# Prompt attentions of a streaming encoder layer: 128-row scores, transposed probabilities, query tiles from last to first

## The chip, the cores and the metric

One core of a Trainium2 chip runs the whole layer in one launch. Five engines work beside each other, each with its own stream of instructions executed in order, joined by semaphores: TensorE (PE in the profile; its weight loads PEld), VectorE (DVE), ScalarE (ACT), GpSimd (POOL) and SyncE (SP, which here only issues DMAs). The metric is the device time of one execution in microseconds; lower is better.

## The reference

One encoder layer for a prompt of 512 tokens and for 8 decode streams of 16 new tokens each with 256 past ones; D_MODEL is 1024, all in fp32. What matters here are the three attentions of the prompt:

```python
# forgetting attention ("fox"), 8 heads x 64, causal
s = einsum('bqhd,bkhd->bhqk', qb, k) * scale + cq[..., None] - ck[..., None, :]
p = softmax(where(kpos <= qpos, s, -inf));  out = einsum('bhqk,bkhd->bqhd', p, v)
# differential attention ("diff"), 4 heads of 2 components x 64, v 128 wide, mask by blocks of 64
s = einsum('bqhcd,bkhcd->bhcqk', qb, k) * scale
p = softmax(where(kpos // 64 <= qpos // 64, s, -inf))
a = p[:, :, 0] - lam * p[:, :, 1];           out = einsum('bhqk,bkhe->bqhe', a, v)
# cross attention to 256 memory tokens ("mem"), 4 heads x 256, no mask
p = softmax(einsum('bqhd,bkhd->bhqk', qb, k) * scale);  out = einsum('bhqk,bkhd->bqhd', p, v)
```

cq and ck are running sums of the log of the forget gates. Around them lie RMS norms, the projections to q, k, v and gates, an output projection, and at the end a mixture of 32 experts (top 1 of 4 groups, top 2 of 8 experts in it) whose weights are read from HBM. All new keys, values and gates are outputs too.

## The kernel before

The kernel is a row of stages, each an `nc.Block()` in which every engine gets its program; a block ends when all engines are through. In order: norm, `project_block` for fox (TensorE from 23.3 us), `prompt_attention` "fp" (135.9 to 220.7), `decode_attention` "fd" (to 277.1); the same three for diff, "dp" from 377.4 to 447.1 and "dd" to 486.7; output projection and residual; memory keys and values, `query_block`, `prompt_attention` "mp" (698.3 to 738.8) and "md" (to 797); residual, router; the experts, which read 96 chunks of 2 MB.

Weights and caches come in numbered chunks through a ring of six 2 MB slots; `load_chunks` issues a range of them on SP, and each stage gets a `chunk_range` so that they are in flight ahead of use. In the projections fp32 products are made of three products of rounded parts: ACT makes the high part (L207), DVE subtracts for the low one (L212), TensorE multiplies (L233 to L235).

`prompt_attention` goes over units (query tile of 128, head, component). TensorE runs `ahead` pairs in front with the scores; DVE takes the row maximum and scales it; ACT does exp with a row sum; DVE makes the reciprocal and writes it onto a diagonal, `dg` (L931); TensorE multiplies the probabilities by it, which turns and normalizes them at once (L817), for diff with both components accumulated; ACT copies the turned tile out (L899); TensorE multiplies it with the values (L835 for two fox heads, L853 for diff and mem). For mem, turning is a transpose and the output is normalized afterwards and turned by `out_turn`. Each fox score tile is three products: the mask (identity times mask, L791), q and k of 64 rows (L793), and four rows with the running sums in high and low parts, RL and RR (L798). The last query tile, with 512 columns, comes last.

`warm_up` runs square fp32 products of the identity (L251), two instructions each: nine at the start of a block, 36 at the end of a projection, 40 or 20 at the end of a decode.

In the fox projection GpSimd fills RL and RR with ones first (L402, L407), and `Gates` makes the running sums on DVE and moves them into RL and RR with eight DMAs of GpSimd. In the fox decode the bias of each stream is made by two products, one of 80 rows (L1122) and one of 64 rows with a tile of ones (L1124). In the diff prompt SP issues a fill of 10 MB of zeros (`blank`) after its chunks; the block waits for it.

Of the kernel before, what the change touches and what calls it, by code (L numbers as in the profile page):

```python
# [23 lines left out]
P = 128  # L24
# [50 lines left out]
def build(nc, a):  # L75
# [37 lines left out]
    with top:  # L113
# [221 lines left out]

        class Gates:
# [3 lines left out]
            def __init__(self, c, nT, nH, RL, RR, CT, L2, bias_l, room):  # L340
                self.nH = nH
                self.wh = dual(c, "wffh", [P, KT, FH])
                self.nT, self.RL, self.RR, self.CT, self.L2, self.bias_l = nT, RL, RR, CT, L2, bias_l
# [7 lines left out]

                self.high = (room[0:FH, 2 * NTOK + 2 * SEQ:2 * NTOK + 3 * SEQ], self.e[:, 0:SEQ])
# [3 lines left out]
                self.cn = sb(c, "gcn", [NB * FH, TD])  # L356
                (self.weights_in, self.cache_in, self.set, self.z_done, self.z_read, self.exp_done, self.lf_done, self.sums_done,
                 self.cache_turned, self.cache_read, self.new_in, self.chained, self.act_chained, self.rows_in,
                 self.lf_turned, self.lfN_done, self.l2_done, self.split_done) = (sem(c, "g_" + n) for n in (
                     "weights_in", "cache_in", "set", "z_done", "z_read", "exp_done", "lf_done", "sums_done", "cache_turned",  # L360
                     "cache_read", "new_in", "chained", "act_chained", "rows_in", "lf_turned", "lfN_done", "l2_done", "split_done"))

            def load(self, sp):
# [9 lines left out]
                sp.dma_start(self.CT[64:80, :], a["c_tri16"]).then_inc(self.cache_in, 16)  # L373
                sp.dma_start(self.bias_l[:, :, :], a["c_sel"]).then_inc(self.cache_in, 16)
# [8 lines left out]
            def move_sums(self, pool):  # L383


                pool.wait_ge(self.set, 5)
                pool.wait_ge(self.sums_done, 1)
                for g in range(FH // 4):
                    for i, rows, row in ((0, self.RL, 2), (1, self.RR, 0)):
                        for x, part in enumerate((self.high[i], self.cc[:, i, :])):  # L390

                            pool.dma_start(r32(rows[row + x:P:32, g, :]), r32(part[4 * g:4 * g + 4, :])).then_inc(self.rows_in, 16)

            def store(self, sp):
# [3 lines left out]
                sp.wait_ge(self.rows_in, 16 * FH)  # L398
                sp.wait_ge(stored, ns[0])

            def constants(self, pool):
                nc.gpsimd.memset(self.one[:, :], 1.0).then_inc(self.set, 1)  # L402
                one = self.one[:, :].unsqueeze(1).broadcast_to([NB * FH, 2, SEQ])
                pool.wait_ge(self.set, 1)
                for rows in (self.RR, self.RL):
                    for p in (0, NB * FH):
                        nc.gpsimd.tensor_copy(r32(rows[p:p + NB * FH, :, :]), one).then_inc(self.set, 1)  # L407

            def products(self, pe):
# [8 lines left out]
                pe.wait_ge(self.cache_in, 64)  # L418
# [24 lines left out]
            def gates(self, dve, link):  # L443
# [15 lines left out]
                link(nc.vector.tensor_scalar(cc[:, 1, :], cc[:, 0, :], -1.0 / SC, None, ALU.mult))  # L459
                link(nc.vector.tensor_scalar(cc[:, 0, :], cc[:, 0, :], 1.0 / SC, None, ALU.mult))  # L460
                for i in range(2):
                    link(nc.vector.tensor_copy(r32(self.high[i]), cc[:, i, :]))
                    ins = nc.vector.tensor_tensor(r32(cc[:, i, :]), cc[:, i, :], r32(self.high[i]), ALU.subtract)
                ins.then_inc(self.sums_done, 1)

            def decode_sums(self, dve, link):
# [3 lines left out]
                link(nc.vector.tensor_tensor_scan(CT[0:64, :], self.one[:, 0:KS], self.raw[:, :], 0.0, ALU.mult, ALU.add))  # L470
                link(nc.vector.tensor_scalar(self.cn[:, :], CT[0:64, PAST:KS], -1.0, None, ALU.mult))
                dve.wait_ge(self.cache_in, 64)
                for b in range(NB):
                    ins = nc.vector.tensor_tensor(
                        self.L2[:, b, :].rearrange("p (h q) -> p h q", h=FH),
                        self.bias_l[0:64, b, :].rearrange("p (h q) -> p h q", h=FH),
                        self.cn[:, :].unsqueeze(1).broadcast_to([64, FH, TD]), ALU.mult)
                ins.then_inc(self.l2_done, 1)
# [3 lines left out]
                dve.wait_ge(self.l2_done, 1)  # L482


        def project_block(tag, nT, nH, qT, kT, vN, st, c0, chunk_range, fox, k_out, v_out, lamcol=None,
# [3 lines left out]
            with ExitStack() as c:  # L489
                if not fox:  # L490
                    lv, lp, ls = sb(c, "lv", [P, 4, HD]), sb(c, "lpr", [P, 2, HD]), sb(c, "ls", [P, 2])
                    lv_loaded, l_chain, l_exp, l_sums = (sem(c, "l_" + n) for n in ("loaded", "chain", "exp", "sums"))
# [36 lines left out]
                with nc.Block() as block:  # L529
                    @block.sync  # L530
                    def _(sp):
                        if not fox:
# [16 lines left out]
                    def _(pool):  # L549
                        if gates is not None:  # L550
                            gates.constants(pool)
                        for i, (w, t) in enumerate(nat):
# [13 lines left out]
                    def _(pe):  # L566
# [48 lines left out]
                        warm_up(ps[1], 36)  # L615

                    def copy_out(eng, copy, g, grp):
                        eng.wait_ge(mmd, g + 1)
                        b0, b1 = ps[2 * (g % 4)], ps[2 * (g % 4) + 1]
                        if grp[0] == "qT":  # L620
                            copy(qT[:, grp[1], 0:half], b0[:, 0:half])
                            return copy(qT[:, grp[1], half:], b1[:, 0:half])
# [11 lines left out]
                        dst = qT if grp[1] == "q" else kT  # L634
# [1724 lines left out]
```

## Time and profile before

| | us |
|---|---|
| median of 3 runs (lowest, highest) | 1431.59 (1430.61, 1480.65) |
| the profiled execution | 1431.7 |
| its span (first to last instruction) | 1429.9 |
| TensorE busy in the span | 1244.1 (87%) |
| VectorE, ScalarE busy | 451.8 (32%), 303.8 (21%) |
| mean granted clock of TensorE | 0.954 |

How to read it: the page's slices say which engine is busy when, windows give the busy time of each engine in one stage, the timeline gives single instructions or runs of like ones in order of start (overlaps of neighbours come from modelled ends of matmuls), and groups by shape give the mean duration of one instruction.

### The profile page before, as it was taken

The page shows a single profiled execution, that of the slowest core. Times are in us where ns is not written, and L with a number is a line of the kernel's source. Part 1 is how long each engine was busy: PE and PEld are TensorE (multiplying, and loading weights), DVE is VectorE, ACT ScalarE, POOL GpSimd, SP SyncE. Part 2 cuts the span into 40 slices and gives each one's busy share as a digit, 9 for nine tenths or more (in the row PEclk, how much of TensorE's full clock was granted, in tenths as well). Part 3 has the DMA queues.
Part 4 walks back from the last instruction along what each step waited for, and adds up shares of the span by engine and source line. Part 5 has one row for each costly group of instructions (what it writes and reads, how often), then busy time and mean ns, then how long its engine had stood idle before and what let it go on. Part 6 is the DMA issues. An engine that isn't in the chain of part 4 may idle for free. (4 is left out here: it accounts for less than half of the span.)

```text
span 1429.9 us, 18384 instructions
## 1 busy us (share of the span) xinstructions
PE 1244.1 (87%) x7136; PEld 830.6 (58%) x7137; DVE 451.8 (32%) x1101; ACT 303.8 (21%) x665; POOL 67.2 (5%) x114
## 2 busy tenths in 40 slices
PE   5999998999998889899988896699999997688880
PEld 4978666777866668679876785444444443223330
DVE  5431443342355453652244434211111010000105
ACT  7110332230133352431223421000000000000002
POOL 1020000000000000000000000000000000000003
PEclk9999999999999999999999996799999999988995
DMA  8124301012670320372406424999999999999996
GB/s 265 67 97 146 123 1 60 8 67 104 231 323 4 126 110 1 118 255 98 172 5 246 149 88 175 385 428 427 428 377 427 430 426 427 429 427 428 428 396 235
DMA packets 74816, 326.64 MB, mean 228 GB/s; under 512 B 18304, under 2 KB 20240, under 8 KB 62464
## 3 DMA queue, kind: packets, MB, share of 16 engines
q1 hardware_dynamic: 66128, 300.53, 52.4%
q0 software_dynamic: 6032, 15.80, 3.0%
q10 hardware_dynamic: 2592, 9.44, 1.6%
q8 instruction: 43, 0.70, 0.2%
q14 instruction: 21, 0.17, 0.0%
HBM read 294.45 MB, written 35.15 MB: 231 GB/s over the span
## 5 line engine op out<-in xcount | busy, mean ns | idle before, releaser
L1918 PE MATMUL bank<-ring,xT 128*64 128x512 f32 x1152 | 267.7, 622 | 38.6 <-DMA ring<-in_w 36.9
L1918 PEld LDWEIGHTS bank<-ring,xT 128*64 128x64 f32 x1152 | 97.3, 144 | 206.2 <-issue 185.4
L1935 PE MATMUL bank<-ring,hT 128*64 128x512 f32 x576 | 127.6, 595 | 16.2 <-ACT hT L1970 14.0
L251 PE MATMUL bank<-ident 128*128 128x128 f32 x672 | 87.1, 293 | 17.8 <-PEq L111 7.7
L2140 DVE TENSOR_TENSOR sg<-bank,sg 128x512 f32<-128x512 f32 x18 | 12.4, 692 | 282.8 <-PE bank L1918 282.8
L251 PEld LDWEIGHTS bank<-ident 128*128 128x128 f32 x672 | 83.9, 207 | 22.0 <-issue 22.0
L1935 PEld LDWEIGHTS bank<-ring,hT 128*64 128x64 f32 x576 | 47.6, 137 | 83.7 <-issue 83.7
L212 DVE TENSOR_TENSOR ring_r<-ring,ring_r 128x512 fp32r<-128x512 f32 x128 | 80.8, 696 | 16.5 <-ACT ring_r L207 16.3
L233 PE MATMUL bank<-ring_r,nH_r 128*128 128x512 f32 x200 | 80.4, 402 | 0.3 <-PE bank L235 0.3
L235 PE MATMUL bank<-ring_r,nT_r 128*128 128x512 f32 x200 | 79.2, 396 | 0.0
L234 PE MATMUL bank<-ring_r,nH_r 128*128 128x512 f32 x200 | 78.8, 394 | 0.0
L207 ACT CAST ring_r<-ring 128x512 fp32r<-128x512 f32 x128 | 69.1, 617 | 26.0 <-PEq L1594 13.7
L1966 ACT ACTIVATE sg<-bank 128x512 f32<-128x512 f32 x18 | 10.7, 597 | 261.7 <-PE bank L1918 261.7
L235 PE MATMUL bank<-ring_r,mixT_r 128*128 128x512 f32 x160 | 63.3, 396 | 0.0
L2145 DVE COPY yb<-bank 128x512 f32<-128x512 f32 x18 | 12.4, 691 | 131.9 <-PE bank L1935 131.9
L1970 ACT COPY hT<-bank 128x512 f32<-128x512 f32 x18 | 10.5, 585 | 175.1 <-PE bank L1926 175.1
L235 PEld LDWEIGHTS bank<-ring_r,nT_r 128*128 128x128 f32 x200 | 37.5, 188 | 9.1
L233 PEld LDWEIGHTS bank<-ring_r,nH_r 128*128 128x128 f32 x200 | 37.6, 188 | 8.7 <-issue 0.5
L234 PEld LDWEIGHTS bank<-ring_r,nH_r 128*128 128x128 f32 x200 | 37.6, 188 | 8.5
L233 PE MATMUL bank<-qnH_r,ring_r 128*128 128x320 f32 x128 | 40.5, 316 | 1.6 <-DVE ring_r L212 1.3
L234 PE MATMUL bank<-mixT_r,ring_r 128*128 128x320 f32 x128 | 39.5, 309 | 0.0
L235 PE MATMUL bank<-qnH_r,ring_r 128*128 128x320 f32 x128 | 39.5, 309 | 0.0
(397 smaller groups left out, 1898.6 us busy)
## 6 DMA issues: line engine op xcount, KB each, us to landing
ring<-in_w SPq DMA_DIRECT2D x96, 2048.0 KB, 30.4
ring<-in_w_in SPq DMA_DIRECT2D x6, 2048.0 KB, 12.4
expert_rows<-dpzero SPq DMA_DIRECT2D x1, 10240.0 KB, 40.7
expert_rows<-yb ACTq DMA_DIRECT2D x18, 512.0 KB, 10.1
ring<-in_cache_mem_k SPq DMA_DIRECT2D x8, 1024.0 KB, 6.1
ring<-in_cache_mem_v SPq DMA_DIRECT2D x8, 1024.0 KB, 8.9
ring<-in_cache_fox_k SPq DMA_DIRECT2D x8, 512.0 KB, 4.7
ring<-in_cache_fox_v SPq DMA_DIRECT2D x8, 512.0 KB, 5.6
```

What stands on the lines that cost most here:

```text
L207: nc.scalar.copy(r32(dst), src).then_inc(self.high_done, 1)
L212: nc.vector.tensor_tensor(r32(x), x, r32(high), ALU.subtract).then_inc(self.low_done, 1)
L233: nc.tensor.matmul(out, r32(xh), r32(yh), start=first, stop=False)
L234: nc.tensor.matmul(out, r32(xh), r32(yl), start=False, stop=False)
L235: return nc.tensor.matmul(out, r32(xl), r32(yh), start=False, stop=last)
L251: nc.tensor.matmul(bank[:, 0:P], ident[:, :], ident[:, :], start=True, stop=True)
L1918: ins = nc.tensor.matmul(ps[2 + i][64 * x:64 * x + 64, :], xT[:, k, 64 * x:64 * x + 64], w(2 * i + x, t)[:, k, :], start=k == 0, stop=k == ...
L1935: ins = nc.tensor.matmul(ps[5 + half][64 * x:64 * x + 64, :], hT[:, k, 64 * x:64 * x + 64], w(4 + x, t)[:, k, half * 512:(half + 1) * 512] ...
L1966: nc.scalar.activation(sg[:, :], ps[2][:, :], ACT.Silu).then_inc(silu_done, 1)
L1970: nc.scalar.copy(hT[:, :, :], ps[4][:, :].rearrange("p (k n) -> p k n", k=ET)).then_inc(hT_ready, 1)
L2140: nc.vector.tensor_tensor(hh[:, :], ps[3][:, :], sg[:, :], ALU.mult).then_inc(hid_done, 1)
L2145: nc.vector.tensor_copy(yb[:, 0:512], ps[5][:, :])
```

## The change

In the two causal attentions a score tile becomes one product over all 128 rows. q and k lie in `qX` and `kX`, one 512-column plane per head: the head's 64 rows, and in the other 64 zeros, except for spare rows. For fox the spare rows hold the running sum beside a row of ones, so the product adds cq - ck; the causal mask is added by one bf16 product of identity and mask. For diff spare rows hold the chunk mask (`c_chunk_q`, `c_chunk_k`), loaded by DMA. GpSimd clears the rest; scaling by 1/sqrt(d) moves into the copies of q. The decode's queries and keys go to `qS`, `kS`. In the diff and fox projections the copies go to halves of 64 partitions, since even and odd heads lie in different halves.

DVE normalizes the probabilities in place, for diff both components into one tile, and TensorE turns them by transposes. Both the turned and the unturned probabilities have four slots (fox: in the ring's sixth slot, so its chunk range is one shorter and the decode's one longer; diff: in a tile that is free by then). Mem's values come out transposed, so `out_turn` and the scaling of its output go. Query tiles of fox and diff run from last to first. The closing warm-ups become 10 everywhere, and one of 8 is added after the first scores. The fox decode takes its bias from one product of 81 rows, and turns 2 of 3 pieces by transposes (mem too, not diff).

```diff
+        def clear_rest(qX, kX, done):
+            for x in (qX, kX):
+                nc.gpsimd.memset(x[64:P, 0:FH:2, :], 0.0)
+                ins = nc.gpsimd.memset(x[0:64, 1:FH:2, :], 0.0)
+            ins.then_inc(done, 1)
...
             def move_sums(self, pool):
-                pool.wait_ge(self.set, 5)
+                pool.wait_ge(self.set, 3)
                 pool.wait_ge(self.sums_done, 1)
-                for g in range(FH // 4):
-                    for i, rows, row in ((0, self.RL, 2), (1, self.RR, 0)):
-                        for x, part in enumerate((self.high[i], self.cc[:, i, :])):
-                            pool.dma_start(r32(rows[row + x:P:32, g, :]), r32(part[4 * g:4 * g + 4, :])).then_inc(self.rows_in, 16)
+                for i, x, p in ((0, self.qX, (64, 0)), (1, self.kX, (96, 32))):
+                    for odd in range(2):
+                        pool.dma_start(x[p[odd]:p[odd] + 1, odd:FH:2, :], self.cc[odd:FH:2, i, :]).then_inc(
+                            self.rows_in, 16)
...
             def constants(self, pool):
                 nc.gpsimd.memset(self.one[:, :], 1.0).then_inc(self.set, 1)
-                one = self.one[:, :].unsqueeze(1).broadcast_to([NB * FH, 2, SEQ])
-                pool.wait_ge(self.set, 1)
-                for rows in (self.RR, self.RL):
-                    for p in (0, NB * FH):
-                        nc.gpsimd.tensor_copy(r32(rows[p:p + NB * FH, :, :]), one).then_inc(self.set, 1)
+                clear_rest(self.qX, self.kX, self.set)
+                pool.wait_ge(self.set, 2)
+                for x, p in ((self.qX, (96, 32)), (self.kX, (64, 0))):
+                    for odd in range(2):
+                        ins = nc.gpsimd.memset(x[p[odd]:p[odd] + 1, odd:FH:2, :], 1.0)
+                ins.then_inc(self.set, 1)
...
         def project_block(...)
+                            sp.wait_ge(cleared, 1)
+                            for x, rows in ((qX, a["c_chunk_q"]), (kX, a["c_chunk_k"])):
+                                for odd in range(2):
+                                    sp.dma_start(x[64 - 64 * odd:64 - 64 * odd + TP, odd:FH:2, :],
+                                                 rows.unsqueeze(1).broadcast_to([TP, FH // 2, SEQ])).then_inc(rows_in, 16)
                         if gates is None:
                             load_chunks(sp, *chunk_range)
+                            sp.wait_ge(rows_in, 16 * 4)
...
-                        warm_up(ps[1], 36)
+                        warm_up(ps[1], 10)
...
-                        dst = qT if grp[1] == "q" else kT
-                        return copy(dst[:, :, grp[2] * P:(grp[2] + 1) * P], b0[:, :].rearrange("p (j n) -> p j n", j=4))
+                        x = qX if grp[1] == "q" else kX
+                        copy(x[0:64, 0:FH:2, t * P:(t + 1) * P], src[0:64])
+                        return copy(x[64:P, 1:FH:2, t * P:(t + 1) * P], src[64:P])
...
         def prompt_attention(...)
+            tiles = range(TP) if mem else range(TP - 1, -1, -1)
+            ahead = 2 if diff else 3
+            LAG = 2
...
-                                nc.tensor.matmul(b[:, n - P:n], ident[:, :], mask[:, :], start=True, stop=False, skip_group_check=True)
-                                ins = nc.tensor.matmul(b[:, 0:n], qT[r0:r0 + 64, j, qt * P:(qt + 1) * P], kT[r0:r0 + 64, j, 0:n], ...)
-                                if fox:
-                                    p0 = 32 * (h % 4)
-                                    ins = nc.tensor.matmul(b[:, 0:n], r32(RL[p0:p0 + 4, ...]), r32(RR[p0:p0 + 4, h // 4, 0:n]), ...)
+                                x = comps * h + cc
+                                ins = nc.tensor.matmul(b[:, 0:n], qX[:, x, q], kX[:, x, 0:n], start=True, stop=not fox, ...)
+                            if fox:
+                                ins = nc.tensor.matmul(b[:, n - P:n], ident_b[:, :], mask_b[:, :], start=False, stop=True, ...)
...
+                                ins = nc.tensor.transpose(ps[2 + i % 2][:, k * P:(k + 1) * P],
+                                                          pb[:, comps * i % 4, k * P:(k + 1) * P], ident[:, :])
...
+                        for u in range(ahead * comps):
+                            scores(u)
+                        warm_up(ps[5], 8)
                         for i in range(len(pairs)):
                             for u in range((i + ahead) * comps, min((i + ahead + 1) * comps, len(units))):
                                 scores(u)
                             turn(i)
+                            if i >= LAG:
+                                values(i - LAG)
...
+                        def normalize(u):
+                            qt, h, cc = units[u]
+                            n = nk(qt) * P
+                            dve.wait_ge(exd, u + 1)
+                            link(nc.vector.reciprocal(rr[:, u:u + 1], rs[:, u:u + 1]))
+                            p, f = pb[:, u % 4, 0:n], rr[:, u:u + 1]
+                            if cc == 0:
+                                ins = nc.vector.tensor_scalar(p, p, f, None, ALU.mult)
+                                if diff:
+                                    link(ins)
+                                else:
+                                    ins.then_inc(nrm, 1)
+                                return
+                            link(nc.vector.tensor_tensor(f, f, lamcol, ALU.mult))
+                            first = pb[:, (u - 1) % 4, 0:n]
+                            nc.vector.scalar_tensor_tensor(out=first, in0=p, scalar=f, in1=first, op0=ALU.mult,
+                                                           op1=ALU.add).then_inc(nrm, 1)
...
+                            nc.vector.reduce_max(mx[:, u % 4:u % 4 + 1], sbank(u)[:, 0:n], AX, negate=True).then_inc(mxd, 1)
+                            if u >= LAG:
+                                normalize(u - LAG)
...
         def decode_attention(...)
+                        if fox:
+                            sp.dma_start(bias_l[0:80, :, :], a["c_sel"]).then_inc(cl, 16)
+                            sp.dma_start(bias_l[80:81, :, :].rearrange("o b (h t) -> o (b h) t", t=TD),
+                                         CT[0:64, PAST:KS]).then_inc(cl, 16)
...
-                                ins = nc.tensor.matmul(S[:, 0:n], L2[:, b, :], ones[:, :], start=False, stop=True,
-                                                       skip_group_check=True)
...
-                        warm_up(ps[6], 40 if fox else 20)
+                        warm_up(ps[6], 10)
```

## Rows read from the trace of the kernel before

**Rows 1.** Page: 40 slices of 35.7 us, busy tenths, granted clock, DMA share.

```profile
PE   5999998999998889899988896699999997688880
...
PEclk9999999999999999999999996799999999988995
DMA  8124301012670320372406424999999999999996
```

**Rows 2.** Windows (stretch; its length, busy us per engine; clock): fox, diff, mem prompt.

```profile
135.90:220.70 84.80, 82.13 (x498) 54.31 (x499) 35.41 (x132) 31.91 (x97) 0.03 (x1) 1.00 0.21 76
377.40:447.10 69.70, 66.06 (x386) 47.91 (x387) 36.17 (x148) 24.30 (x80) 0.98 (x2) 1.00 0.62 243
698.30:738.80 40.50, 36.05 (x192) 30.40 (x193) 20.29 (x64) 14.61 (x49) 0.03 (x1) 0.99 0.40 156
```

**Rows 3.** Timeline of PE, one fox head, last query tile (start, busy, instruction).

```profile
202.92 0.39 PE L791 MATMUL bank<-fpmask,ident 128*128 128x128 f32 x2
203.24 1.12 PE L793 MATMUL bank<-fkT,fqT 64*128 64x512 f32 x2
204.29 0.50 PE L798 MATMUL bank<-RR_r,RL_r 4*128 4x512 f32 x1
204.72 1.16 PE L817 MATMUL bank<-mixT,fpp 128*128 128x128 f32 x8
205.81 1.09 PE L835 MATMUL bank<-mixT,fvN_ 128*64 128x128 f32 x16
```

**Rows 4.** Timeline of PE, one head of the mem prompt.

```profile
702.96 1.03 PE L785 MATMUL bank<-mkT,mqT 128*128 128x256 f32 x4
703.82 0.38 PE L820 MATMUL bank<-ident,mpp 128*128 128x128 f32 x2
704.04 1.03 PE L853 MATMUL bank<-mvN,mppt 128*128 128x256 f32 x4
```

**Rows 5.** Timeline of PE, end of the fox projection.

```profile
127.27 8.28 PE L251 MATMUL bank<-ident 128*128 128x128 f32 x72
```

**Rows 6.** Groups by line and shape, DVE (total us, mean ns; idle before).

```profile
L931 DVE TENSOR_SCALAR mixT<-ident,fprr 128x128 f32<-128x128 f32 x32 | 9.2, 286 | 1.1
...
L976 DVE TENSOR_REDUCE fpmx<-bank 128x1 f32<-128x512 f32 x8 | 5.5, 688 | 2.4 <-PE bank L798 2.3
...
L1354 DVE SCALAR_TENSOR_TENSOR nT<-nT,mss,mgd 128x128 f32<-128x128 f32 x20 | 5.3, 346 | 0.0
L925 DVE RECIPROCAL fprr<-fprs 128x1 f32<-128x1 f32 x32 | 5.2, 161 | 21.0 <-ACT fpp L916 21.0
...
L976 DVE TENSOR_REDUCE fpmx<-bank 128x1 f32<-128x128 f32 x8 | 2.3, 288 | 12.6 <-PE bank L798 12.6
...
L1348 DVE TENSOR_SCALAR mgd<-mgd 128x128 f32<-128x128 f32 x1 | 0.2, 219 | 0.0
```

**Rows 7.** Groups by line and shape, ACT, 135 to 278 us.

```profile
L916 ACT ACTIVATION_READ_ACCUMULATOR fpp<-bank,fpmx 128x1 f32 x32 | 6.4, 201 | 0.0
...
L916 ACT ACTIVATE fpp<-bank,fpmx 128x128 f32<-128x128 f32 x8 | 3.0, 372 | 3.1 <-DVE fpmx L977 3.1
...
L899 ACT COPY mixT<-bank 128x128 f32<-128x128 f32 x8 | 2.1, 265 | 8.8 <-PE bank L817 8.8
```

**Rows 8.** Page, DMA issues: KB, median us to landing.

```profile
expert_rows<-dpzero SPq DMA_DIRECT2D x1, 10240.0 KB, 40.7
```

**Rows 9.** Timeline of POOL, start of the fox projection.

```profile
23.90 2.61 POOL L407 CAST RR_r<-gone 64x1024 fp32r<-64x1024 f32 x2
```

**Rows 10.** Timeline of DVE, the same stretch.

```profile
25.53 1.52 DVE L212 TENSOR_TENSOR ring_r<-ring,ring_r 128x512 fp32r<-128x512 f32 x1
...
30.73 0.68 DVE L212 TENSOR_TENSOR ring_r<-ring,ring_r 128x512 fp32r<-128x512 f32 x1
```

**Rows 11.** Timeline of PE, one stream of the fox decode.

```profile
249.17 0.72 PE L1124 MATMUL bank<-fdones,L 64*128 64x272 f32 x2
249.82 1.09 PE L1099 MATMUL bank<-ident,ring 128*128 128x128 f32 x8
```

More of the change, by code:

```diff
@@ L458, in gates @@
                 link(nc.vector.tensor_tensor_scan(cc[:, 0, :], self.one[0:FH, :], self.lf[:, 0:SEQ], 0.0, ALU.mult, ALU.add))
[L459 to L464, printed above, removed]
+                nc.vector.tensor_scalar(cc[:, 1, :], cc[:, 0, :], -1.0, None, ALU.mult).then_inc(self.sums_done, 1)
             def decode_sums(self, dve, link):
@@ L469, in decode_sums @@
                 dve.wait_ge(self.cache_read, 1)
[L470 to L478, printed above, removed]
+                nc.vector.tensor_tensor_scan(CT[0:64, :], self.one[:, 0:KS], self.raw[:, :], 0.0, ALU.mult,
+                                             ALU.add).then_inc(self.CT_done, 1)
                 dve.wait_ge(self.lf_turned, 1)
@@ L761, in _ @@
                     def _(sp):
-                        if not mem:
-                            sp.dma_start(mask[:, :], a["c_causal" if fox else "c_chunk"]).then_inc(md, 16)
+                        if fox:
+                            sp.dma_start(mask[:, :], a["c_causal"]).then_inc(md, 16)
                         if chunk_range:
@@ L874, in _ @@
-                        finish = []
-                        if not mem:
-                            warm_up(ps[0])
-                            pe.wait_ge(md, 16)
+                                ends = dict(start=k == 0, stop=k == nk(qt) - 1)
+                                p = pt[:, i % 4, k * P:(k + 1) * P]
+                                if fox:
+                                    for x in range(2):
+                                        ins = nc.tensor.matmul(b[64 * x:64 * x + 64, (h // 2) * P:(h // 2 + 1) * P],
+                                                               vN[:, k, (h - 1 + x) * HD:(h + x) * HD],
+                                                               pt[:, (i - 1 + x) % 4, k * P:(k + 1) * P],
+                                                               skip_group_check=True, **ends)
+                                elif diff:
+                                    ins = nc.tensor.matmul(b[:, h * P:(h + 1) * P], p, vN[:, k, h * P:(h + 1) * P], **ends)
@@ new lines, in values @@
+                            if mem:
+                                for j in range(2):
+                                    o = (2 * h + j) % 4 * P
+                                    for k in range(2):
+                                        ins = nc.tensor.matmul(b[:, o:o + P], vN[:, k, (2 * h + j) * P:(2 * h + j + 1) * P],
+                                                               pt[:, i % 4, k * P:(k + 1) * P], start=k == 0, stop=k == 1)
+                            ins.then_inc(pvd, 1)
@@ L962, in tile_out @@
[L962 to L968 removed]
+                            if fox and qt == TP - 1:
+                                keys_stored(dve)
@@ new lines, in put @@
+                            j = 4 * (h // 2) if mem else 0
+                            nc.vector.tensor_copy(out[:, j:j + 4, qt * P:(qt + 1) * P],
+                                                  b[:, :].rearrange("p (j n) -> p j n", j=4)).then_inc(ond, 1)
+                        if fox:
+                            nc.vector.tensor_copy(ident_b[:, :], ident[:, :]).then_inc(narrowed, 1)
+                            dve.wait_ge(md, 16)
+                            nc.vector.tensor_copy(mask_b[:, :], mask[:, :]).then_inc(narrowed, 1)
@@ L1020, in decode_attention @@
                 dg = sb(c, tag + "dg", [P, 2, P]) if diff else None
-                ones = sb(c, tag + "ones", [64, KS]) if fox else None
+                bias_l = sb(c, tag + "bias", [81, NB, P]) if fox else None
                 comb = sb(c, tag + "comb", [P, P]) if diff else None
```

365 lines of the change are left out of this document (143 added, 222 removed).

## The prediction

> **What bounds the kernel now.** I read the page first: its slices of 35.7 us say that TensorE is busy for eight or nine tenths of every slice from the second to the 24th, and that the DMA share stands at 9 from the 26th slice to the last but one [rows 1]. So there are two regimes. In the last 530 us the experts' weights stream through six ring slots at the DMA's full rate. Before that DMA has room, and what shortens a stage shortens the way to the stream's start. The stream is not far ahead when it starts (chunks are loaded in the order of use, into slots that the stages before still hold), so I let it move rigidly: a microsecond saved before 800 us is one at the end.
>
> Then the stages. Each ends in a barrier of all engines, so each has its own bound. In the three prompt attentions TensorE is busy 82.1 of 84.8 us, 66.1 of 69.7 and 36.1 of 40.5, DVE and ACT about half of it or less, at a granted clock of 0.99 or 1.00 [rows 2]: TensorE bounds them. The timeline of one fox head shows what it does [rows 3], read as start to start: mask 0.32, scores from 64 rows 1.05, the four forget rows 0.43, the turn by a diagonal matrix 1.09 for eight instructions, values 1.09 for two heads, of which neighbouring rows overlap by some 0.07 (0.51 each): 3.4 us at 512 columns.
>
> **The change, part by part.** Predicted against the profiled execution, 1431.7 us (span 1429.9), 0.1 from the median.
>
> *Prices.* The mem prompt already has 128-row scores and transposes [rows 4]: four instructions of 256 columns take 0.86, so 512 columns, in the two instructions of an fp32 product, take 0.86 as well, 384 0.65, 256 0.43, 128 0.22; two transposes take 0.22, 0.11 each. Other 128-column instructions take 8.28/72 = 0.115 [rows 5]; I use 0.115 for both. On DVE a maximum is 0.69 at 512 and 0.29 at 128, so 0.00104 per column, a reciprocal 0.16 (0.20 with its link), the combining scalar_tensor_tensor 0.35 at 128, so 0.75 at 512 [rows 6]. For normalizing in place two rows bound the price: a 128x128 tensor_scalar by a constant takes 0.219, one by a per-partition factor 0.286 [rows 6]. The new one has a per-partition factor, so I take the latter with the maximum's slope: 0.69, 0.55, 0.42, 0.29; by the other 0.42 at 512. On ACT exp, its accumulator read and the copy are 0.37 + 0.20 + 0.27 = 0.84 at 128 columns [rows 7].
>
> *Fox prompt.* TensorE per head at 512: scores 0.86, mask as one bf16 product 0.15, turn 4 x 0.115 = 0.46, values 0.51: 1.98; then 1.52, 1.06, 0.61. The mask isn't in the trace as bf16: nothing if it slips into a gap, 0.42 if it costs as much as the two instructions of the fp32 one at their busiest; nearest is one 128-column instruction with a little for the switch. DVE per head: 1.58, 1.3, 1.04, 0.77; ACT at most 1.5, and 0.84 at 128, where it leads. (1.96 + 1.51 + 1.06 + 0.84) x 8 = 43.0. Added: 0.1 per head of hand-offs (0 to 0.3) 3.2, the start (warm-up, first score, the narrowing of the mask behind a load) 2.5, the new warm-up of 16 instructions less what it covers 1.4, the tail of a last head 2.6, barrier 1: 53.7 for 84.8, **-31.1**. Mask and hand-offs alone leave -8 to +15 around it.
>
> *Diff prompt.* A pair has two score tiles, but one turn: TensorE 1.72 + 0.46 + 8 x 0.115 = 3.10 at 512, then 2.33, 1.55, 0.78. DVE per pair at 512: 2 x 0.69 maxima, 2 x 0.20 reciprocals, 0.69 + 0.07 scaling and link, 0.20 lambda, 0.75 combining = 3.49; then 2.93, 2.41, 1.88. So DVE becomes the bound: 10.7 x 4 = 42.8, with four copies out at 0.69 2.8, start 3.1, tail 1.9, barrier 1: 51.6 for 69.7, **-18.1** (-20.8 with the cheaper scaling, -13 if waits between the engines add 0.3 per pair). It can't go under about 46, as the zero fill of 10 MB takes 40.7 us from an issue some 5 us into the stage [rows 8].
>
> *Mem prompt.* Values come out transposed, so the turns of the output and its scaling go: 16 x (0.86 + 0.22 + 0.92) = 32.0, warm-ups 2.1 + 1.8, tail 1.9: 37.8 for 40.5, **-2.7** (0 if the new warm-ups don't overlap the loads).
>
> *Projections.* The warm-ups at both ends go from 72 to 20 instructions, 52 x 0.115 = 6.0 each [rows 5]; what ends next is the last store's issue, about 2 us after the warm-up's start, so all of it counts: **-12.0**. In the fox one, GpSimd's casts of ones go [rows 9], beside which DVE's 0.68 subtractions take 1.52 [rows 10], four of them, while TensorE waits for them: **-3**. GpSimd now clears 64x2048 regions four times and writes four rows of ones, some 2.1 each by elements: 17 us of memsets. Does a memset slow DVE as the cast does? The trace doesn't show one beside a subtraction: 0 if not, some eleven subtractions at +0.85 if so. I take 0, since the casts read SBUF and a memset doesn't. The Trainium skill ("SBUF — State Buffer", Who interferes with whom) has the same cut: a two-input DVE instruction contends with a GpSimd one that reads SBUF, not with one that only writes; no run here shows it for memsets. The doubled copies of q and k (halves of 64 partitions) lie in DVE's and ACT's slack, both idle for more than half of these stages; without it they'd cost 0.3 per copy. GpSimd's row DMAs drop from eight to four, and in the diff projection SP waits for the memsets (8 us), with four row DMAs and the chunk loads queued behind; the chunks in use are loaded already, so nothing (0 to 3).
>
> *Decodes.* In the fox one the product with ones goes, 0.65 per stream [rows 11], x 8 = 5.2; two of three turns lose an instruction each, 0.23 x 8 = 1.8; the end's warm-up goes from 80 to 20 instructions, 60 x 0.115 = 6.9: **-13.9** (2 less if the new load of the bias rows is late for the first stream). Diff and mem decodes end on their output DMAs, not on the shortened warm-ups: 0.
>
> Sum: -31.1 - 18.1 - 2.7 - 12.0 - 3 - 13.9 = -80.8, so **1350.9, say 1351 us**.
>
> **The rivals.** *Memsets lock DVE as casts do.* Eleven subtractions in the fox projection at +0.85 instead of none, 9.4, and 2 in the diff one: 1362. For it: the casts' rows; against it: a cast reads, a memset doesn't.
>
> *Hand-offs.* Four engines pass each head on; if each hand-off costs 0.3 more (10 for fox, 5 for diff), the prompts give back 15: 1366. The old order hid this behind a TensorE that was always busy. *The other way*, no hand-offs, a free mask and the cheaper scaling: -15, 1336.
>
> *TensorE's clock in the diff prompt.* There TensorE is busy only 31 + 4 of 51.6 us. Two slices with six tenths busy (the 25th and 26th) have a clock of 0.6 and 0.7 [rows 1], though their gaps are long ones. At 1.2 GHz the pairs would take twice 31 = 62 for 42.8: +19, 1370.
>
> *Slower.* The low clock holds through all three prompts and the fox decode behind them, because transposes have replaced matmuls there. TensorE's work doubles: fox 41.4 to 82.8 (+40 over its bound), diff +19, mem +32, the decode's eight streams of 3.9 +31: +122, 1473. It decides once over 81 us of such doubling come together, nearly all of the prompts. Against it: the mem prompt's window has 0.99 with two transposes in every ten instructions [rows 2, 4]. The Trainium skill ("TensorE: Matmul & The Clock Gate", Part 4: PE-mode transpose) speaks for it: a transpose doesn't count as busy for the clock as a matmul does. By that rule alone the time would be this 1473; the rows seen so far disagree.
>
> *It doesn't reach the end*: the weight stream, not the stages before it, sets the time, and its start doesn't move: 1431. Against it: the DMA share is 0 to 7 in every slice but the first before [rows 1].
>
> **How the numbers follow.** A measurement of this kernel can tell about 2% (29 us) from no change. Chances: forecast 0.57 (1341 to 1361 by itself), memsets 0.12, hand-offs 0.12, the better way 0.08, clock in the diff prompt 0.06, no effect 0.025, slower 0.025. The range of 1335 to 1372 takes in all but the last two and the far ends of the others. All cases but these two are faster by over 2% (under 1403): faster 0.94, same 0.03, slower 0.03.
>
> **What would show it.** Fox prompt of about 54 us with TensorE busy nine tenths of it, the bf16 mask at 0.15; diff prompt of about 52 with DVE busy most of it; the scaling at 0.69 for 512 columns; DVE's subtractions at 0.68 beside the memsets; a fox decode near 42; the stream's start some 80 us earlier at the same rate. Wrong would make it a clock under 0.9 in a prompt, a DVE or ACT waiting on the other in turn, or a stream that starts with more chunks still to fetch.

## The result, and the profile after

The changed kernel takes 1365.26 us in the median (1359.79 to 1371.41) for 1431, a ratio of 0.954 with a 95% interval of 0.951 to 0.956; the kernel before ran at 1430 to 1435 us in its undisturbed runs and at 1469 to 1485 in the others, which are left out. So it is faster by 66 us where 81 were forecast, and 14 us above the predicted 1351: inside the wide range (1335 to 1372), which takes in most of the rivals, but outside the 1341 to 1361 that the prediction gave its own forecast.

The page after, to be read against [rows 1] (the span is in its first line):

```profile
span 1362.7 us, 17298 instructions
...
PE   5998979998887889999887974999999978888870
...
PEclk9999999998988999999998977999999999888995
DMA  8123203124905004714064229999989999999987
```

The regimes are as before: the DMA share stands at 8 or 9 from the 25th slice to the last but one. New is a granted clock of 0.8 in the 10th, 12th, 13th and 22nd slices (slices of 34.1 us: the starts of the diff prompt, of the diff decode and of the stages behind it, and the end of the mem decode), where it was 0.9 or more. Stage by stage, each from its first TensorE instruction to that of the next stage (the before column from the same starts):

| stage | before | forecast | change |
|---|---|---|---|
| fox projection | 112.6 | -9.0 | -4.2 |
| fox prompt | 84.8 | -31.1 | -25.4 |
| fox decode | 56.4 | -13.9 | -15.5 |
| diff projection | 100.4 | -6.0 | -0.8 |
| diff prompt | 69.6 | -18.1 | -22.8 |
| mem prompt (with the queries) | 103.9 | -2.7 | +2.4 |
| diff and mem decodes | 102.5 | 0 | -2.9 |
| all else | 799.7 | 0 | +2.0 |
| span | 1429.9 | -80.8 | -67.2 |

The time from the last decode to the end, 628.3 us before, is 629.2 after: the stream moved rigidly. The three prompts after, as windows like [rows 2]:

```profile
131.80:191.20 59.40, 52.46 (x371) 34.47 (x371) 32.53 (x102) 31.99 (x97) 0.06 (x1) 0.95 0.22 77
331.60:378.40 46.80, 39.66 (x218) 29.38 (x218) 36.90 (x116) 24.06 (x80) 0.93 (x1) 0.94 0.93 361
630.10:673.10 43.00, 37.13 (x259) 32.76 (x259) 18.16 (x56) 15.49 (x49) 0.08 (x1) 1.00 0.38 147
```

TensorE is no longer near all of its stage (52.5 of 59.4, 39.7 of 46.8, 37.1 of 43.0). Four readings of the trace say why, and became the theories that were tried.

**The projection does not end with its warm-up.** TensorE's timeline at the end of the fox projection (first the short closing warm-up, then the prompt's opening one):

```profile
124.18 2.47 PE L251 MATMUL bank<-ident 128*128 128x128 f32 x20
131.80 4.18 PE L251 MATMUL bank<-ident 128*128 128x128 f32 x18 [5.16 <-PEq L523]
135.78 1.91 PE L814 MATMUL bank<-fkX,fqX 128*128 128x512 f32 x2
```

The closing warm-up is over at 126.65, the next stage starts at 131.80, and its opening warm-up takes 4.18 us for what takes 2.25 at 2.4 GHz: TensorE has idled 5.16 us and starts at the lower level, 1.2 GHz (the granted clock is 0.50 from 131.80 to 135.98). Such a start is called cold below, one at the full clock warm. No busy row explains the wait. The rows of the block's end, L523 (instruction: duration in ns, shortest, median, longest, then first and last start), do:

```profile
L523 POOLq DRAIN  x2: 6487/6564/6642, 125.0 to 324.7; - x2
L523 SPq DRAIN  x2: 7/64/122, 126.2 to 325.9; - x2
```

GpSimd's drain, the wait of an engine for its own work at a block's end, starts behind its last store of v (issued at 125.05) and takes 6.5 us in both projections; SP, which issues its DMAs otherwise, needs 0.1. What it waits for shows in that store, here from issue to landing:

```profile
out_s_fv<-fvN_ POOLq DMA_DIRECT2D x1, 256.0 KB, 5.8
```

The store lands at 130.90, the drain ends at 131.52. So it is in both projections of all runs here: the drain ends 0.25 to 0.8 us behind the landing of GpSimd's last DMA. Before the change it took 7.5 us in the fox projection and ended at 135.64, 0.09 after the warm-up in [rows 5], which covered it:

```profile
L529 POOLq DRAIN  x2: 6695/7108/7521, 128.1 to 369.8; - x2
```

**TensorE and DVE wait on each other in the fox prompt.** Timeline of two heads, scores of 384 columns, turns and values still of 512, all engines, rows chosen (scores L814, turn L828, values L847 on TensorE; maximum L946 and scaling L911 on DVE):

```profile
152.54 0.91 PE L814 MATMUL bank<-fkX,fqX 128*128 128x384 f32 x2
...
153.35 0.61 PE L828 MATMUL bank<-ident,ring 128*128 128x128 f32 x4
153.55 0.56 DVE L946 TENSOR_REDUCE fpmx<-bank 128x1 f32<-128x384 f32 x1 [1.61 <-PE bank L817]
...
154.22 0.49 DVE L911 TENSOR_SCALAR ring<-ring,fprr 128x512 f32<-128x512 f32 x1
...
154.76 0.66 PE L828 MATMUL bank<-ident,ring 128*128 128x128 f32 x4
...
155.35 1.09 PE L847 MATMUL bank<-ring,fvN_ 128*64 128x128 f32 x16
...
156.37 0.91 PE L814 MATMUL bank<-fkX,fqX 128*128 128x384 f32 x2
```

From score to score of like kind 3.83 us go by for two heads, 1.92 each, where the forecast's prices for this mix (0.65, 0.15, 0.46 and 0.51) come to 1.77. DVE stood 1.61 us until a score was there; behind that maximum in its queue lies the scaling of two heads earlier (154.22), and for that scaling TensorE's turn waits until 154.76, with the next values and score queued behind the turn. Scores run three heads ahead, but the scaling two behind, which leaves one head of slack, and every second head has the values of two on TensorE. TensorE loses little in the rows above, more in others; the longest wait of the 384-column heads, and all waits of the turns for a scaling from 140 to 190 us (total us, times, longest):

```profile
161.87 0.55 PE L828 MATMUL bank<-ident,ring 128*128 128x128 f32 x3 [0.89 <-DVE ring L911]
```

```profile
PE bank L828 <- DVE ring L911: 5.6, 11, 0.9
```

**In the mem prompt DVE stands in the copies out.** The same kind of rows there:

```profile
647.71 1.03 PE L810 MATMUL bank<-mkT,mqT 128*128 128x256 f32 x4
647.91 0.69 DVE L933 COPY mixT<-bank 128x512 f32<-128x512 f32 x1 [2.61 <-PE bank L857]
648.52 0.41 DVE L946 TENSOR_REDUCE mpmx<-bank 128x1 f32<-128x256 f32 x1
...
649.04 0.35 DVE L911 TENSOR_SCALAR mpp<-mpp,mprr 128x256 f32<-128x256 f32 x1
...
649.45 0.33 PE L828 MATMUL bank<-ident,mpp 128*128 128x128 f32 x1 [0.71 <-DVE mpp L911]
```

The copy of finished output (L933) waits 2.61 us for values that TensorE has only just been given, and the next maximum and scaling are behind it; TensorE then idles 0.71 us for its turn.

**What came out better.** The diff prompt was forecast at 51.6 and takes 46.8. The scaling in place, by shape, and one pair of 128 columns on DVE, from maximum to maximum:

```profile
L911 DVE TENSOR_SCALAR ring<-ring,fprr 128x512 f32<-128x512 f32 x8 | 3.9, 487 | 0.3
...
L911 DVE TENSOR_SCALAR ring<-ring,fprr 128x128 f32<-128x128 f32 x8 | 2.3, 287 | 0.3
```

```profile
370.00 0.29 DVE L946 TENSOR_REDUCE dpmx<-bank 128x1 f32<-128x128 f32 x1
370.21 0.15 DVE L908 RECIPROCAL dprr<-dprs 128x1 f32<-128x1 f32 x1
370.39 0.16 DVE L917 TENSOR_TENSOR dprr<-dprr,lamcol 128x1 f32<-128x1 f32 x1
370.59 0.35 DVE L919 SCALAR_TENSOR_TENSOR nH<-nH,dprr 128x128 f32<-128x128 f32 x1
370.86 0.28 DVE L946 TENSOR_REDUCE dpmx<-bank 128x1 f32<-128x128 f32 x1
371.06 0.15 DVE L908 RECIPROCAL dprr<-dprs 128x1 f32<-128x1 f32 x1
371.25 0.29 DVE L911 TENSOR_SCALAR nH<-nH,dprr 128x128 f32<-128x128 f32 x1
371.57 0.29 DVE L946 TENSOR_REDUCE dpmx<-bank 128x1 f32<-128x128 f32 x1
```

At 512 columns the scaling takes 0.49, nearer the cheap bound (0.42) than the dear one (0.69), though at 128 it takes the dearer row's 0.287: the slope is half a maximum's, and the error was to join that row with the maximum's slope. And the pair takes 1.57 us from 370.00 to 371.57 for a forecast of 1.88 (at 256, 384 and 512 columns the pairs take 2.03, 2.50 and 2.97, always some 0.31 under their forecast with the scaling put right). Most of it is overlap: a row's duration is longer than its distance to the next row by up to 0.08 where nothing links them (0.29, but 0.21 to the next).

DVE is the bound, as forecast: between its first maximum (336.62) and its last scaling (375.85) it idles 0.8 us.

Beside GpSimd's memsets (first fence) the subtractions of DVE take 0.68, as without them, where casts made them 1.52 [rows 9, 10]:

```profile
24.00 1.81 POOL L340 MEMSET fqX<- 64x2048 f32 x1
```

```profile
24.93 0.68 DVE L212 TENSOR_TENSOR ring_r<-ring,ring_r 128x512 fp32r<-128x512 f32 x1
```

TensorE's wait for those subtractions fell from 3.8 to 1.3 us (before, then after):

```profile
PE bank L233 <- DVE ring_r L212: 3.8, 4, 1.9
```

```profile
PE bank L233 <- DVE ring_r L212: 1.3, 7, 0.2
```

So 2.5 of the step's 3 came, and the rival of locking memsets is out. With the rule cited from the Trainium skill ("SBUF — State Buffer", Who interferes with whom) this agrees.

### The profile page after: what moved, and what is told of

Same layout as the page of the kernel before. It is cut to its first block and busy times, and to the rows that moved or that the text cites. A ratio compares the mean times of both kernels' runs of the same rounds, so it can differ in the third digit from the quotient of the medians.

```text
span 1362.7 us, 17298 instructions
## 1 busy us (share of the span) xinstructions
PE 1153.0 (85%) x6654; PEld 764.7 (56%) x6655; DVE 450.5 (33%) x1017; ACT 304.9 (22%) x665; POOL 81.5 (6%) x119
## 5 line engine op out<-in xcount | busy, mean ns | idle before, releaser
L251 PE MATMUL bank<-ident 128*128 128x128 f32 x534 | 78.8, 314 | 30.0 <-PEq L523 10.5
L251 PEld LDWEIGHTS bank<-ident 128*128 128x128 f32 x534 | 75.2, 227 | 35.4 <-issue 35.3
## 6 DMA issues: line engine op xcount, KB each, us to landing
expert_rows<-dpzero SPq DMA_DIRECT2D x1, 10240.0 KB, 38.8
```

What stands on the lines that cost most here:

```text
L251: nc.tensor.matmul(bank[:, 0:P], ident[:, :], ident[:, :], start=True, stop=True)
```

## The experiments

Each edit is to the changed kernel unless said otherwise. Stage lengths are taken as in the table; from run to run, in stages that an edit leaves alone, they repeat within 0.1 us in the mem prompt, within 0.9 in the projections, the diff prompt (by how cold it starts) and, but for one run, the fox decode, and within 2 to 3 in the mem decode and the weight stages, while whole times scatter by 3 to 12 us; so verdicts rest on stages, and less than 0.9 in a diff prompt says nothing.

**Closing warm-up of the projections back to 36 products.**

```diff
-                        warm_up(ps[1], 10)
+                        warm_up(ps[1], 36)
```

> The changed kernel with the projections' closing warm-ups back at 36 products (72 instructions) instead of 10. Theory: in the changed kernel a projection does not end with its warm-up but 6.5 us after GpSimd's last store of v is issued (about 131.7 and 331.5 us), with TensorE idle for 5 us and starting the prompt at half its clock. Then 8.3 us of warm-up cost only 0.7 to 1.1 us per projection, and the prompt's own warm-up falls from 4.2 to 2.25 us, its first scores too: fox projection 109.1 instead of 108.3, fox and diff prompt each 2 to 3 us shorter, in all 2 to 4 us faster. Rival (the forecast's step): the warm-up sets the end, so each projection gets 6.0 us longer, in all 12 slower.

The fox projection took 109.3 (+0.9), the diff one 100.3 (+0.8), the fox prompt 56.7 (-2.7), the diff prompt 45.3 (-1.6); 1360.05 us in all, 0.949 of before (0.947 to 0.951). The theory holds: 26 products cost not 6.0 us but 0.9 and 0.8, and the shorter warm-up costs more in the next stage's clock than it saves.

**Stores of v issued by ACT**, in a loop behind its copies.

```diff
-                                drained(pool, i)
-                                pool.dma_start(v_out(g[2]), vN[:, g[2], :]).then_inc(stored_v, 16)
...
+                                drained(act, i)
+                                act.dma_start(v_out(g[2]), vN[:, g[2], :]).then_inc(stored_v, 16)
```

> The changed kernel with the stores of v in both projections issued by ACT behind its copies, not by GpSimd. Theory: GpSimd's wait for its own DMAs ends the stage, so without it the fox projection ends at about 127 instead of 131.7 and the diff one 5 us earlier too, and TensorE, idle for 1 us only, starts both prompts at full clock (warm-up 2.25 instead of 4.2 us): 4.5 + 4.5 + 2 x 2.5 = 14 us faster. Rival: the end is the landing of the stores or the loads issued at that time, whoever issues them: no difference.

The cause is confirmed and the gain is not. ACT's drain behind the same stores is short:

```profile
L523 ACTq DRAIN  x2: 158/196/233, 125.4 to 325.7; - x2
```

The next stage starts at 127.19, while ACT's last store lands at 130.35: it was GpSimd's drain that waited for the landing. The projections take 103.5 (-4.9) and 94.9 (-4.6), but the fox prompt 64.7 (+5.4) and the diff prompt 48.5 (+1.7), 1366.58 us in all. Two new waits took the place of the drain. In the fox prompt, the landing of the mask (median from issue to landing) and TensorE's start:

```profile
fpmask<-in_c_causal SPq DMA_DIRECT2D x1, 64.0 KB, 7.6
```

```profile
127.19 2.25 PE L251 MATMUL bank<-ident 128*128 128x128 f32 x18 [0.30 <-PEq L523]
135.03 2.08 PE L814 MATMUL bank<-fkX,fqX 128*128 128x512 f32 x2 [5.60 <-DVE fpmaskb L939]
```

The opening warm-up is back at 2.25, but TensorE then stands 5.60 us for the narrowed mask: its 64 KB took 7.6 us, behind the cache chunks issued just before on the same queue (it landed at 134.73, 0.2 us after the last of them); in the changed kernel 3.1. In the diff prompt, the issue of the zero fill and TensorE's next start after it:

```profile
336.98 5.29 SPq L787 DMA_DIRECT2D expert_rows<-dpzero  x1
```

```profile
376.24 0.98 PE L251 MATMUL bank<-ident 128*128 128x128 f32 x3 [4.88 <-PEq L777]
```

DVE's last copy there ends at 372.1, but the next stage starts at 376.2: the fill, issued 9.2 us into the stage and landed 38.8 later, at 375.8, now ends it.

**The same, with the mask loaded in the projection.**

```diff
+                sp.dma_start(self.early[0][:, :], a["c_causal"]).then_inc(self.early[1], 16)   # in Gates.load
-                            sp.dma_start(mask[:, :], a["c_causal"]).then_inc(md, 16)           # in the prompt
```

> The stores of v issued by ACT as in the run before, and the fox mask loaded at the start of the projection instead of at the start of the prompt. Theory: with the stores on ACT the fox prompt starts 4.9 us sooner, but the mask, 64 KB behind 2 MB of cache chunks issued just before on the same queue, takes 7.6 us to land and TensorE stands 5.6 us for it, so nothing is gained. With the mask there already the fox prompt takes 56 to 57 us instead of 64.7, the whole 1353 to 1356. Rival: what holds the first scores is not the mask alone (the prompt stays over 60).

Fox prompt 56.6, all 1355.33 us (0.947, 0.943 to 0.952). As expected.

**Scores four heads ahead.**

```diff
-            ahead = 2 if diff else 3
+            ahead = 2 if diff else 4
```

> The changed kernel with scores four heads ahead instead of three in the fox and mem prompts. Theory: the 12 us that TensorE loses in the fox prompt are a loop: DVE starts a maximum only when TensorE has issued that score, which stands behind the turn two heads back, and that turn waits for a scaling which DVE does behind the last maximum. One score more breaks it: fox prompt 59.4 to 50 to 53 us, mem prompt 42.9 to 40. Rival: the loss is plain latency from engine to engine in every head, which a score more does not shorten: both prompts unchanged within 1 us.

Fox prompt 54.4 (-5.0), so the loop was there, though less of it went than expected. What is left of TensorE's waits for the scaling, from 142 to 182 us:

```profile
PE bank L828 <- DVE ring L911: 2.9, 4, 0.9
```

Mem prompt 43.7 (+0.8), where the theory was wrong: one score more is no help against the copies out. 1361.06 us in all.

**Copies out one unit later.**

```diff
-                                todo.append((u + (LAG + 2) * comps, qt, h))
+                                todo.append((u + (LAG + 3) * comps, qt, h))
```

> The changed kernel with DVE's copies of finished output out of PSUM one unit later in its order (in diff one pair). Theory: DVE stands still in that copy until TensorE has finished values it has only just been given, and the maxima queue behind it; eight such copies in the mem prompt cost 0.7 us each, four in the fox prompt about 1: mem prompt 42.9 to 38, fox prompt 59.4 to 56. Rival: these waits lie in slack, and the loop of scores sets both: unchanged within 1 us.

Mem prompt 36.9 (-6.0), fox prompt 56.7 (-2.7; 1.0 of that is a start that was less cold, as its opening warm-up took 3.70), diff prompt 47.0, no change that shows. DVE's waits in the mem prompt's copies out fall from 17.6 us to:

```profile
DVE mixT L933 <- PE bank L857: 4.3, 8, 1.5
```

1356.41 us in all (0.946, 0.943 to 0.950). The theory holds, and for the mem prompt it is all of the excess over the forecast's 37.8.

**Transposes as products with the identity.**

```diff
-                                ins = nc.tensor.transpose(ps[2 + i % 2][:, k * P:(k + 1) * P],
-                                                          pb[:, comps * i % 4, k * P:(k + 1) * P], ident[:, :])
+                                ins = nc.tensor.matmul(ps[2 + i % 2][:, k * P:(k + 1) * P],
+                                                       pb[:, comps * i % 4, k * P:(k + 1) * P], ident[:, :], start=True,
+                                                       stop=True)
```

> The changed kernel with the three prompts' transposes as fp32 products with the identity, two instructions for one. Theory: 0.115 us more per 128 columns on TensorE, 9.2 us in the fox prompt, where TensorE and its turn lie on the loop (59.4 to 66 to 69), 3.7 in the mem prompt (42.9 to 46), and 0 to 3 in the diff prompt, where DVE is the bound with 3.3 us per pair against 3.6 on TensorE. Rival: transposes keep the clock low, so products run at a higher clock and cost less than half of that; the clock of the stretches between warm-ups would rise from what it was.

Fox prompt 64.9 (+5.5, or 6.8 when the start, 1.3 us less cold, is taken out), mem prompt 46.7 (+3.8), diff prompt 47.5 (+0.7, no change that shows); 1375.15 us in all. Mem pays for its 32 more instructions to within a tenth (3.7); fox pays three quarters of 9.2, and most of the rest comes out of TensorE's waits for the scaling, which fall from 5.6 us to 3.6. The clock in the prompts' inner stretches (the same columns as the windows above):

```profile
140.00:193.00 53.00, 49.33 (x393) 36.92 (x393) 28.85 (x94) 27.98 (x88) 0.00 (x0) 1.00 0.09 31
637.00:679.00 42.00, 36.77 (x264) 33.18 (x262) 17.36 (x55) 13.71 (x47) 0.00 (x0) 1.00 0.32 127
```

It is 1.00 with products as it is 1.00 with transposes in the changed kernel (140 to 188 us, and 635 to 671). So the slower rival finds nothing here. The rule of the Trainium skill ("TensorE: Matmul & The Clock Gate", Part 4: PE-mode transpose), that transposes do not count for the clock, is neither borne out nor refuted: in the fox prompt the 80 transposes of 0.11 us are some 9 of 59.4 us, with other products between them, and a stage of transposes alone was not tried.

**Query tiles from first to last.**

```diff
-            tiles = range(TP) if mem else range(TP - 1, -1, -1)
+            tiles = range(TP)
...
```

> The changed kernel with the query tiles of the fox and diff prompts from first to last, as before. Theory: the order changes only the ends of the stage: the first score is 0.2 us long instead of 0.9, the last head's chain of maximum, exp, scaling, turn, copy, values and copy out about 2.5 us longer; each prompt 1 to 3 us longer, the whole 2 to 5 slower. Rival: short heads at the end leave the engines waiting on each other, so the descending order costs: each prompt 1 to 3 us shorter.

Fox prompt 58.6 (-0.8), diff prompt 48.1 (+1.3), 1368.36 us in all (1367.4 to 1369.9): neither theory holds for both prompts, and together they change by 0.5; the order as such is worth nothing that shows. (The fox decode behind it took 44.8 instead of 40.9, at a clock of 0.89; why the clock fell in that run is open.)

**All mends together**, and the zero fill awaited at the end of the diff decode.

```diff
# v on ACT, mask early, ahead 4, copies out later as above, and in the diff prompt:
-                            sp.wait_ge(bd, 16)
# at the end of the diff decode's SP program:
+                        if blanked is not None:
+                            sp.wait_ge(blanked, 16)
```

> All four mends at once: stores of v on ACT, the mask early, scores four heads ahead in fox and mem, copies out one unit later; and the zero fill waited for at the end of the diff decode instead of the prompt, since it now ends the diff prompt (its issue 9.3 us into the stage and 38.8 to landing). Theory: fox projection 103.5, fox prompt 49 to 51, diff projection 95, diff prompt 44 to 45, mem prompt 37: in all 1330 to 1338. Rival: the mends share the same slack, so that they give no more than the two best, 1345 to 1350.

Fox projection 103.5, fox prompt 49.1, diff projection 94.9, diff prompt 44.1, mem prompt 37.4: 1337.44 us (0.936, 0.932 to 0.940). The mends add up.

**The combined kernel with the fill's wait back in the prompt.**

```diff
+                            sp.wait_ge(bd, 16)
-                        if blanked is not None:
-                            sp.wait_ge(blanked, 16)
```

> The combined kernel with the wait for the zero fill back at the end of the diff prompt. Theory: with the stores on ACT the stage starts earlier but the fill is issued 9.4 us into it and takes 38.8 to land, so the stage ends with the fill: diff prompt 48 to 48.5 us instead of 44.1, with TensorE idle some 5 us before the decode. Rival: the diff prompt's gain in the combined kernel comes from the later copies out, and it stays at 44 to 45.

Diff prompt 48.5 (+4.4), 1341.06 us: the fill it is.

**The combined kernel without the second warm-up.**

```diff
-                        warm_up(ps[5], 8)
```

> The combined kernel without the warm-up of 8 products behind the first scores. Theory: TensorE has to wait there anyway, for the first head's maximum, exp and scaling, so each prompt changes by less than 0.7 us, at an unchanged clock. Rival (the forecast's terms): the 16 instructions stand on the path, fox prompt 1.4 and mem prompt 1.8 us shorter; or the wait in their place lowers the clock and the prompts get 2 us or more longer.

Fox prompt 47.3 (-1.8), mem prompt 35.6 (-1.8), diff prompt 43.6 (-0.5): the theory fell, the forecast's terms (1.4 and 1.8) were nearly right, and the clock in these prompts did not suffer (1.00, 0.99 and 1.00 below). 1333.79 us (0.930, 0.926 to 0.934), the fastest of all. Its three prompts:

```profile
126.40:173.70 47.30, 45.26 (x355) 30.55 (x355) 32.48 (x102) 31.00 (x97) 0.05 (x1) 1.00 0.36 135
309.50:353.00 43.50, 35.95 (x202) 25.42 (x202) 36.84 (x116) 24.10 (x80) 0.91 (x2) 0.99 1.04 407
610.00:645.60 35.60, 34.09 (x243) 31.50 (x243) 18.22 (x56) 15.03 (x49) 0.07 (x1) 1.00 0.47 178
```

TensorE is busy 45.3 of 47.3 us in fox and 34.1 of 35.6 in mem, DVE 36.8 of 43.5 in diff: now each has the bound that the forecast gave it. TensorE's waits for a scaling in the fox prompt, 5.6 us in the changed kernel, are down to 0.9.

## Why the prediction was right and where it was off

**Bound and direction: right.** TensorE's time in the prompts was what could be cut, what was saved before 800 us came out at the end to within 1 us, and no rival of "no effect" or "slower" has anything for it. The rival of a low clock in the diff prompt is out too: 0.94 over the stage with its cold start, 0.99 in the last run above. What the one-product scores gave by themselves was not tried.

**Closing warm-ups: the step that failed.** "What ends next is the last store's issue, about 2 us after the warm-up's start, so all of it counts: -12.0". The issue is over then, but GpSimd's drain behind it, which waits for the store's landing, takes another 6.5 us. The trace before held it already: in the fox projection the drain ended 0.09 us behind the warm-up, so a shorter warm-up had nothing to give there, and in the diff one it ended at 376.46, 0.75 before TensorE's own at 377.21, and 0.8 us is what was gained. Of the 12.0 us, 1.7 came in the fox projection (4.2 less the 2.5 of the casts) and 0.8 in the diff one, and the idle time cost 2.7 and 1.6 in the prompts' cold starts (shown by the warm-up put back). The 1.7 is not all the warm-up's: the drain was 1.0 us shorter than before. Together +1.8 instead of -12.0: 13.8 us, as much as the whole miss of 13.6.

**Fox prompt: right in kind, hand-offs too small.** 53.7 forecast, 59.4 measured. Warm, it is 56.7; with the loop and the copies mended 49.1, for 50.5 in the sum without its hand-offs. So the hand-offs cost 7.6 us, 0.24 per head, where 0.1 was taken and 0.3 was the bound. They are for the most part no latency, which was the picture behind that figure, but an order: a scaling behind a maximum behind a score, which scores further ahead and later copies undo. It is near the sign of being wrong that the prediction gave (DVE and ACT waiting on each other in turn), with TensorE in ACT's place. The mask cost 0.06 from start to start, not 0.15, which saves 2.9 us over 32 heads, so some hand-offs are left in the 49.1. (The prediction's sum takes 1.96 and 1.51 per head where its own terms give 1.98 and 1.52, 0.2 us in all.)

**Diff prompt: right in kind, too dear.** DVE is the bound as forecast (36.9 of 46.8 us busy, 0.8 idle between its first maximum and its last scaling). 16 pairs x 0.31 us, most of it overlap between rows, = 5.0, and 1.6 for the scaling at 0.49, 0.42 and 0.35 where 0.69, 0.55 and 0.42 were taken: 6.6 too much, against 6.3 measured on the warm stage (51.6 less 45.3). The floor by the zero fill was real, but it is no fixed 46: it is the fill's issue and landing, 45 us with the issue 6.0 into the stage in the changed kernel, and 48.5 once the stage started earlier and the issue came 9.2 into it.

**Mem prompt: wrong sign.** -2.7 forecast, +2.4 measured. The terms for TensorE hold (36.9 with the copies later, for 37.8); the sum had no term for DVE standing in a copy, which cost 6.0 us: the second step that failed.

**Decodes.** -15.5 for -13.9 in fox. The mem decode's 2.4 is mostly its start, at full clock now (its opening warm-up 2.25 instead of 4.18).

That the total is off by no more than 13.6 us is in part luck: 13.8 for the drain and the cold starts, 0.5 for the casts, 3.0 in the warm fox prompt, 5.1 in mem and 2.0 elsewhere stand against 6.3 in the warm diff prompt, 1.6 in the fox decode and 2.9 in the other two. That the total lies on the 1366 of the hand-offs rival is chance too: that rival wanted 10 us more than forecast in fox and 5 more in diff, and 5.7 more and 4.8 less were measured.

## What to carry to other kernels

Before a filler at a stage's end is cut, look for what each engine does up to the barrier, waits of its sequencer included: a drain shows in no busy row. In a pipeline of in-order engines count the slack in units (how far the producer runs ahead, less how far the consumer's second step lags behind its first), and place copies out where what they wait for is already done, for everything else on that engine queues behind them. And after each mend, read which wait is late next: the mask, then the zero fill, took what the faster end of the projections had given.

## What the runs showed of the hardware that was not expected

- GpSimd's drain at the end of a projection took 5.9 to 8.0 us behind its last DMA issue and ended 0.25 to 0.8 us after that DMA had landed, in all runs; ACT's, once it issues the same stores, takes 0.2 and is over before they land, SP's 0.1.
- A load of 64 KB landed in 3.1 us when the queue's last 2 MB had been issued more than 5 us before, and in 7.6, 0.2 us behind them, when they had been issued within the 3 us before it.
- tensor_scalar in place with a per-partition factor takes 0.287 us at 128 columns and 0.487 at 512, from SBUF to SBUF: 0.0005 per column, half of a maximum's 0.00104, which reads PSUM.
- Behind an idle of 5.16 us the 18 instructions of an opening warm-up took 4.18 us (the level of 1.2 GHz) and the first scores were slow too; behind one of 0.30 us they took 2.25. The idle time alone does not tell: behind 1.06 us they took 2.25 at 191.18 and 4.18 at 378.44.
